# The last layer norm of a mixture-of-experts block: row means from a column product, both tiles summed in PSUM, the samples' last steps on GpSimd

## The diff under test

The sums over the columns of the old rows (`sums_y`, up to the block before the last) are taken by ScalarE during the last block, into `total`. The last block's own row sums come as a product of `sel_q[1]` with the one-column sum of `yq[1]`; `less`, minus the mean, is built from both. TensorE sums both tiles in PSUM, bank by bank: an identity product of the old rows, then `own_rows`. ScalarE squares each bank with the bias `less`, and VectorE reads each bank after ScalarE has. The sample rows' four last steps are on GpSimd.

```diff
-    ln2, squares, centred = [ring[:, s] for s in own[0:2]], ring[:, own[3]], ring[:, own[4]]
+    ln2, centred = [ring[:, s] for s in own[0:2]], [ring[:, s] for s in own[3:5]]
     ends = Taker(arena, own[2] * SLOT, (own[2] + 1) * SLOT)
     yq, sel_q = [ends(CHUNK), ends(CHUNK)], [ends(T_WIDE), ends(T_WIDE)]
-    shares, total, less, spread_of = ends(2, 8), ends(2, 4), ends(2), ends(2)
+    shares, total, less, spread_of = ends(2, 8), ends(2), ends(2), ends(2)
+    parts, less_old, y_total = ends(2, 4), ends(2), ends(1)
...
+            pool.wait_ge(S["f_lnq"], 128)
+            pool.wait_ge(S["f_smv"], 1)
+            pool.wait_ge(S["f_dev"], 1)
+            pool.tensor_scalar(acc_s, acc_s, s_nmean, None, ALU.add).then_inc(S["f_sm"], 1)
+            pool.wait_ge(S["f_sm"], 1)
+            pool.tensor_tensor(acc_s, acc_s, ln_rows[:, 0, :], ALU.mult).then_inc(S["f_sm"], 1)
+            pool.wait_ge(S["f_sm"], 2)
+            pool.wait_ge(S["f_srs"], 1)
+            pool.tensor_scalar(acc_s, acc_s, s_rstd, None, ALU.mult).then_inc(S["f_sm"], 1)
+            pool.wait_ge(S["f_sm"], 3)
+            pool.tensor_tensor(acc_s, acc_s, ln_rows[:, 1, :], ALU.add).then_inc(S["f_so"], 1)
...
+            def old_total(t):
+                A.activation(ye, sums_y[:, t], ACT.Copy, accum_out=total[:, t:t + 1]).then_inc(S["f_total"], 1)
...
+                    for t in (0, 1):
+                        act.wait_ge(S["d_paired"], 4 * t + 4)
+                        if t:
+                            act.wait_ge(S["f_total"], 1)
+                        old_total(t)
...
-            A.copy(yq[1], ps[:, 4, :]).then_inc(S["f_y"], 1)
+            A.activation(yq[1], ps[:, 4, :], ACT.Copy, accum_out=y_total).then_inc(S["f_y"], 1)
...
-            def totals(t):
+            act.wait_ge(S["f_total"], 2)
+
+            def deviation(t):
                 for c in range(4):
+                    if t and c == 2:
+                        act.wait_ge(S["f_var"], 1)
+                        A.activation(s_rstd, ps[:, 7, 1:2], ACT.Sqrt, bias=r_("eps")).then_inc(S["f_sstd"], 1)
                     chunk = slice(c * CHUNK, (c + 1) * CHUNK)
-                    act.wait_ge(S["f_add" if t == 0 else "f_comb"], c + (1 if t == 0 else 3))
-                    src = sums_y[:, 0, chunk] if t == 0 else ps[:, SUM_BANK + c, :]
-                    A.activation(squares[:, chunk] if t == 0 else sums_y[:, 1, chunk], src, ACT.Copy, accum_out=total[:, t, c:c + 1]).then_inc(S["f_total"], 1)
-                act.wait_ge(S["f_total"], 4 * t + 4)
-                A.activation(shares[:, t, 0:4], total[:, t, :], ACT.Copy, scale=-1.0 / D, accum_out=less[:, t:t + 1]).then_inc(S["f_less"], 1)
-
-            def deviation(t):
-                act.wait_ge(S["f_less"], t + 1)
-                A.activation(squares, sums_y[:, t], ACT.Square, bias=less[:, t:t + 1], accum_out=spread_of[:, t:t + 1]).then_inc(S["f_sq"], 1)
-                act.wait_ge(S["f_sq"], t + 1)
-                A.activation(rstd[:, t:t + 1], spread_of[:, t:t + 1], ACT.Sqrt, scale=1.0 / D, bias=r_("eps")).then_inc(S["f_std"], 1)
-
-            totals(0)
+                    act.wait_ge(S["f_comb"], 4 * t + c + 2)
+                    A.activation(ye[:, chunk], ps[:, 4 * t + c, :], ACT.Square, bias=less[:, t:t + 1], accum_out=parts[:, t, c:c + 1]).then_inc(S["f_sq"], 1)
+                act.wait_ge(S["f_sq"], 4 * t + 4)
+                A.activation(shares[:, t, 0:4], parts[:, t, :], ACT.Copy, scale=1.0 / D, accum_out=spread_of[:, t:t + 1]).then_inc(S["f_var_t"], 1)
+                act.wait_ge(S["f_var_t"], t + 1)
+                A.activation(rstd[:, t:t + 1], spread_of[:, t:t + 1], ACT.Sqrt, bias=r_("eps")).then_inc(S["f_std"], 1)
+
+            act.wait_ge(S["f_less"], 1)
             deviation(0)
             act.wait_ge(S["f_mean"], 1)
-            A.activation(s_nmean, ps[:, 1, 0:1], ACT.Copy, scale=-1.0).then_inc(S["f_dev"], 1)
+            A.activation(s_nmean, ps[:, 7, 0:1], ACT.Copy, scale=-1.0).then_inc(S["f_dev"], 1)
             act.wait_ge(S["f_dev"], 1)
             A.activation(s_dev, s_mv[:, 0:1], ACT.Square, bias=s_nmean).then_inc(S["f_dev"], 1)
-            totals(1)
-            act.wait_ge(S["f_var"], 1)
-            A.activation(s_rstd, ps[:, 1, 1:2], ACT.Sqrt, bias=r_("eps")).then_inc(S["f_sstd"], 1)
             deviation(1)
...
             def less_mean(t):
-                v.wait_ge(S["f_less"], t + 1)
-                if t == 0:
-                    v.wait_ge(S["f_ln"], 32)
-                else:
-                    v.wait_ge(S["f_o"], 2)
-                v.scalar_tensor_tensor(centred, sums_y[:, t], less[:, t:t + 1], ln2[0], ALU.add, ALU.mult).then_inc(S["f_sub"], 1)
+                for c in range(4):
+                    chunk = slice(c * CHUNK, (c + 1) * CHUNK)
+                    v.wait_ge(S["f_comb"], 4 * t + c + 2)
+                    v.wait_ge(S["f_sq"], 4 * t + c + 1)
+                    last = v.scalar_tensor_tensor(centred[t][:, chunk], ps[:, 4 * t + c, :], less[:, t:t + 1], ln2[0][:, chunk], ALU.add, ALU.mult)
+                last.then_inc(S["f_sub"], 1)
 
             def normed(t):
                 v.wait_ge(S["f_std"], t + 1)
                 v.wait_ge(S["f_sub"], t + 1)
                 for half in (0, 1):
                     cols = slice(half * D // 2, (half + 1) * D // 2)
-                    v.scalar_tensor_tensor(sums_y[:, t, cols], centred[:, cols], rstd[:, t:t + 1], ln2[1][:, cols], ALU.mult, ALU.add).then_inc(S["f_o"], 1)
-
+                    v.scalar_tensor_tensor(sums_y[:, t, cols], centred[t][:, cols], rstd[:, t:t + 1], ln2[1][:, cols], ALU.mult, ALU.add).then_inc(S["f_o"], 1)
+
+            v.wait_ge(S["f_total"], 2)
+            done.link(v.tensor_scalar(less_old, total, -1.0 / D, None, ALU.mult))
+            v.wait_ge(S["f_lin"], 1)
+            v.scalar_tensor_tensor(less, ps[:, 6, 0:2], -1.0 / D, less_old, ALU.mult, ALU.add).then_inc(S["f_less"], 1)
             v.wait_ge(S["f_comb"], 1)
-            for c in range(4):
-                chunk = slice(c * CHUNK, (c + 1) * CHUNK)
-                v.tensor_tensor(sums_y[:, 0, chunk], sums_y[:, 0, chunk], ps[:, c, :], ALU.add).then_inc(S["f_add"], 1)
-            v.wait_ge(S["f_comb"], 2)
-            done.link(v.tensor_tensor(acc_s, acc_s, ps[:, SAMPLE_BANK, :], ALU.add))
+            done.link(v.tensor_tensor(acc_s, acc_s, ps[:, 7, :], ALU.add))
             done.link(v.bn_stats(s_stat, acc_s))
             v.bn_aggr(s_mv, s_stat).then_inc(S["f_smv"], 1)
+            v.wait_ge(S["f_ln"], 32)
+            v.wait_ge(S["f_less"], 1)
             less_mean(0)
             normed(0)
             less_mean(1)
-            v.wait_ge(S["f_lnq"], 128)
             v.wait_ge(S["f_sstd"], 1)
-            v.reciprocal(s_rstd, s_rstd)
-            done.link(v.scalar_tensor_tensor(acc_s, acc_s, s_nmean, ln_rows[:, 0, :], ALU.add, ALU.mult))
-            v.scalar_tensor_tensor(acc_s, acc_s, s_rstd, ln_rows[:, 1, :], ALU.mult, ALU.add).then_inc(S["f_so"], 1)
+            v.reciprocal(s_rstd, s_rstd).then_inc(S["f_srs"], 1)
             normed(1)
...
             def last_sums():
                 pe.wait_ge(S["f_y"], 1)
 
-                def second_sum(c):
-                    pe.matmul(ps[:, SUM_BANK + c, :], ident, sums_y[:, 1, c * CHUNK:(c + 1) * CHUNK], start=True, stop=False)
-
-                for c in range(4):
-                    last = own_rows(c, 1, 0, c, True)
-                last.then_inc(S["f_comb"], 1)
-                second_sum(0)
-                pe.wait_ge(S["f_add"], 1)
-                own_samples(SAMPLE_BANK, 1).then_inc(S["f_comb"], 1)
-                for c in range(1, 4):
-                    second_sum(c)
-                for c in range(4):
-                    own_rows(SUM_BANK + c, 1, 1, c, False).then_inc(S["f_comb"], 1)
-                pe.wait_ge(S["f_add"], 2)
-                pe.wait_ge(S["f_smv"], 1)
-                pe.matmul(ps[:, 1, 0:1], same, s_mv[:, 0:1], start=True, stop=True).then_inc(S["f_mean"], 1)
-                pe.wait_ge(S["f_dev"], 2)
-                pe.matmul(ps[:, 1, 1:2], same, s_mv[:, 1:2], start=True, stop=False)
-                pe.matmul(ps[:, 1, 1:2], same, s_dev, start=False, stop=True).then_inc(S["f_var"], 1)
+                for t in (0, 1):
+                    last = pe.matmul(ps[:, 6, t:t + 1], sel_q[1][:, t * P:(t + 1) * P], y_total, start=True, stop=True)
+                last.then_inc(S["f_lin"], 1)
+                own_samples(7, 1).then_inc(S["f_comb"], 1)
+                for t in (0, 1):
+                    for c in range(4):
+                        bank = 4 * t + c
+                        if bank == 6:
+                            pe.wait_ge(S["f_less"], 1)
+                        if bank == 4:
+                            pe.wait_ge(S["f_smv"], 1)
+                            pe.matmul(ps[:, 7, 0:1], same, s_mv[:, 0:1], start=True, stop=True).then_inc(S["f_mean"], 1)
+                        if bank == 6:
```

(32 more changed lines are left out.)

## The program it belongs to

```python
def _post_block(x, feats, w_o, ln1_g, ln1_b, moe, ln2_g, ln2_b):
    h = _layer_norm(DEEPNORM_ALPHA * x + feats @ w_o, ln1_g, ln1_b)
    return _layer_norm(DEEPNORM_ALPHA * h + _hmoe(h, *moe), ln2_g, ln2_b)
```

## The kernel as it stood

| what | before |
|---|---|
| median of 3 runs | 1653.22 us (1653.11 to 1659.95) |
| the profiled execution | 1652.81 us, span 1651.0 us |
| TensorE matmul busy | 1359.7 us (82%) |
| VectorE busy | 591.1 us (36%) |
| ScalarE busy | 281.1 us (17%) |
| GpSimd busy | 89.4 us (5%) |
| data moved | 591.24 MB, mean 358 GB/s |
| chain that ended last | DMA 40%, TensorE 23%, VectorE 1%, ScalarE 1% |

### Profiler output for the unedited kernel

One profiled execution on the slowest core, in us unless ns is written; L12 is line 12 of the kernel. 1 busy time (PEld: TensorE's weight loads), 2 busy tenths in 40 slices (PEclk: granted clock), 3 DMA queues, 4 the chain that ended last, 5 costly groups with the idle time before them and its releaser, 6 DMA issues.

```text
span 1651.0 us, 24641 instructions
## 1 busy us (share of the span) xinstructions
PE 1359.7 (82%) x10641; PEld 846.8 (51%) x10641; DVE 591.1 (36%) x1263; ACT 281.1 (17%) x659; POOL 89.4 (5%) x112
## 2 busy tenths in 40 slices
PE   8999999999998799986865877668787576686675
PEld 6887888888865577742322333223332232232332
DVE  2845567687686121283401212012030120120125
ACT  0022301201364010131010111101111011011113
POOL 1220011010232000010000000000000000000000
PEclk9999999999999899998888989888898788797798
DMA  9985486897699898469999999999999999999996
GB/s 347 378 280 196 158 287 223 300 336 262 248 378 423 304 290 328 153 262 415 427 428 426 428 420 426 428 426 427 399 429 426 428 426 428 427 425 428 426 427 254
DMA packets 139874, 591.24 MB, mean 358 GB/s; under 512 B 9056, under 2 KB 98672, under 8 KB 106864
## 3 DMA queue, kind: packets, MB, share of 16 engines
q1 hardware_dynamic: 122624, 497.70, 75.8%
q0 software_dynamic: 10432, 75.82, 11.8%
q10 hardware_dynamic: 6704, 16.08, 2.5%
HBM read 580.54 MB, written 17.45 MB: 362 GB/s over the span
## 4 chain that ended last, share of the span: by engine, by line
DMA 40%; PE 23%; DVE 1%; ACT 1%; issue 0%; DVEq 0%; SPq 0%
DMA arena<-in_w_up 38%; PE ps L2188 9%; PE ps L2129 7%; PE ps L2206 3%; PE ps L2157 2%; DMA arena<-in_w_down 1%; DMA arena<-in_w_o 1%; PE ps L2163 1%; PE ps L2120 1%; ACT arena L1663 1%; PE ps L2215 0%; PE ps L2116 0%; PE ps L2344 0%; PE ps L2248 0%; ACT arena L1731 0%
## 5 line engine op out<-in xcount | busy, mean ns | idle before, releaser
L2188 PE MATMUL ps<-arena 128*32 128x256 f32 x4352 | 343.5, 486 | 239.3 <-DMA arena<-in_w_up 237.7
L2188 PEld LDWEIGHTS ps<-arena 128*32 128x32 f32 x4352 | 185.2, 138 | 412.1 <-issue 366.5
L687 PE MATMUL ps<-arena 128*128 128x264 f32 x1600 | 365.5, 386 | 0.4 <-ACT arena L382 0.4
L687 PEld LDWEIGHTS ps<-arena 128*128 128x128 f32 x1600 | 299.8, 190 | 50.4 <-issue 1.7
L1922 DVE TENSOR_TENSOR arena<-arena,ps 64x256 f32<-64x256 f32 x34 | 14.4, 425 | 480.9 <-ACT arena L1667 480.9
L2129 PE MATMUL ps<-arena 128*128 128x264 f32 x512 | 121.3, 395 | 6.8 <-PEq L2413 4.8
L2206 PE MATMUL ps<-arena 128*32 128x512 f32 x1088 | 124.1, 595 | 0.6 <-ACT arena L1671 0.4
L2129 PEld LDWEIGHTS ps<-arena 128*128 128x128 f32 x512 | 97.4, 193 | 29.8 <-issue 11.2
L1667 ACT ACTIVATE arena<-ps 64x256 f32<-64x256 f32 x34 | 12.8, 375 | 571.8 <-PE ps L2188 571.8
L2157 PE MATMUL ps<-arena 128*32 128x512 f32 (+1 forms) x816 | 98.5, 595 | 1.0 <-DVE arena L1871 1.0
L1680 ACT COPY arena<-ps 32x512 f32<-32x512 f32 x128 | 73.7, 576 | 134.2 <-PE ps L2206 122.4
(11 more groups left out here) (483 smaller groups left out, 1093.0 us busy)
## 6 DMA issues: line engine op xcount, KB each, us to landing
arena<-in_w_gate SPq DMA_DIRECT2D x60, 2048.0 KB, 31.1
arena<-in_w_up SPq DMA_DIRECT2D x60, 2048.0 KB, 34.1
arena<-in_w_down SPq DMA_DIRECT2D x59, 2048.0 KB, 31.3
arena<-in_w_in SPq DMA_DIRECT2D x50, 1024.0 KB, 10.3
arena<-in_w_o SPq DMA_DIRECT2D x16, 1024.0 KB, 11.1
arena<-in_w_down SPq DMA_DIRECT2D x10, 1024.0 KB, 31.1
arena<-in_w_up SPq DMA_DIRECT2D x8, 1024.0 KB, 33.4
arena<-in_w_gate SPq DMA_DIRECT2D x8, 1024.0 KB, 27.4
```

Source lines behind the costliest of these rows:

```text
L687: last = pe.matmul(ps[:, n % 2, 0:T], ring[:, slot, k, cols], x[:, k, :], start=(k == 0), stop=(k == KT - 1))
L2188: last = pe.matmul(ps[BS * q:BS * q + BS, 0, 0:CHUNK // 2], xs[:, kk * 4 + i, :], w[:, at:at + CHUNK // 2], start=(k == 0), stop=(k == KT ...
```

## Timing with the edit

The edit hardly moved the run time (+0.45%).

| what | before | after |
|---|---|---|
| median, us (all runs) | 1653.11 (1652.78 to 1659.95, 7 runs) | 1662.11 (1660.42 to 1665.35, 7 runs) |
| ratio to before | | 1.0045, 95% interval 1.0032 to 1.0059 |
| the profiled execution, us | 1652.81 | 1660.82 |
| its span, us | 1651.0 | 1659.0 |
| start of ScalarE's copy of the last expert output out of PSUM, us | 1630.17 | 1630.13 |

A forecast was written before the change was run, and what follows sets the result against it. Expert weights bound the kernel up to the tail, then TensorE: from 1630.9, products and samples (0.5, 1.0, 13.8, 0.9) fill the last bank at 1647.1; 0.8 + 0.8 more put final products 3.4 us later: 1656.6 us, 8 in 10 between 1651.6 and 1659.6.

The forecast's parts named there:

- nothing before the tail moves: Up to the last expert's output: the weights set the time, and the old rows' sums moved to about 1616 to 1621 cost nothing.
- the alternated products don't overlap: TensorE in the tail: a full-array product between two row-group products prevents overlap, 13.8 us for eight banks against 5.7 before.
- The rival: TensorE's tail products overlap, a bank takes near 1.15 us, VectorE sets the pace: 1652.2 us; no chance of its own given.
- 0.86 + 0.86 = 1.72 us a bank: TensorE's tail banks: identity product plus row-group product, two passes each at near 0.43 us a pass; 13.8 us for eight.
- the second term: GpSimd's last two sample steps, beside the final products, end just about when those start and add nothing or some tenths.

## Looking back

### Why the prediction was wrong in size and right in direction

The forecast was 1656.6 us, 3.4 us slower; the measured median was 1662.11 against 1653.11, outside the range of 1651.6 to 1659.6. The ratio of 1.0045 (1.0032 to 1.0059) means some 7 us. Below, the tail is the stretch from ScalarE's copy of the last expert output to the end, and the final products are VectorE's last two operations on a tile.

**The main cause of the loss.** In each of eight PSUM banks TensorE now makes an identity product over all 128 rows of its array and then one over a group of 32 rows. Before, four such row-group products ran side by side, 8 passes in 1.14 us. Alternated, each product takes 1.05 us alone, eight banks take 16.7 us, and the last bank is full 19.87 us after the last expert output starts to be copied. With the row-group products put side by side again and nothing else changed, the tail from that copy to the end fell from 28.87 to 22.72 us (20.83 before the change), and the kernel took 1.0007 of the time before (0.9993 to 1.0021). About half of these 6.15 us are the turns from one shape of product to the other (3.05, shown below); the rest, by subtraction, is that the row-group products no longer run side by side, which the forecast had counted.

**Right: nothing before the tail moves.** The weights' last long wait was 34.51 us before and 34.82 after, and the last copy starts at 1630.17 and 1630.13. The old rows' sums, moved a block earlier, ran at 1615.88 and 1618.81 while ScalarE had nothing else to do.

**Right: the alternated products don't overlap.** The rival, that they overlap, a bank takes 1.15 us and the end comes a microsecond early, is out: 2.10 us a bank.

**Wrong, the step that failed: "0.86 + 0.86 = 1.72 us a bank".** The 0.43 us a pass came from a run of six identity passes, all of one shape. A product that follows one of another shape costs 0.19 us more, and here nearly every product does. With the row-group products replaced by products over all rows, in the same order and banks, each took 0.86 us instead of 1.05, the last bank was full 2.92 us sooner and the tail became 3.05 us shorter. That is the 2.9 us by which the last bank was late (forecast 1647.1, measured 1650.0; eight banks 13.8 forecast, 16.7 measured). It could be read before the change, in the chain of waits (L2344 is the identity product, L2248 the samples):

```profile
1631.95 1.06 PE ps L2344 x2
1633.01 0.99 PE ps L2248 x8
1634.00 2.77 PE ps L2344 x6
```

A single identity product after row-group products took 1.06 us, and six identity passes after the samples' products 2.77, which is 0.19 more than 6 x 0.43.

**Wrong, the second term: GpSimd's last steps for the sample rows, beside the final products, "add nothing or some tenths".** They added 1.5 us. VectorE's pairs of final products took 3.98 and 2.91 us beside them instead of 2.48, and GpSimd's scaling step 2.65 us beside VectorE, so that the samples' stores were issued at 1655.9, after all others. With the steps on VectorE, in a gap where it waited, both pairs took 2.48 us, and from tile 1's final products to the end it took 5.65 us instead of 7.18. The mistake was to price each engine's work as if it ran alone. Of the 1.5 us, 1.07 are what GpSimd's scaling step took beyond the 1.58 of its other step of that kind; the rest, as an estimate, is that its two steps would be longer than VectorE's pair even so (1.58 + 1.26 against 2.48), which the forecast had not added up. The Trainium skill, "SBUF — State Buffer", section "Who interferes with whom", states that a VectorE instruction with two SBUF inputs contends with a GpSimd instruction that reads SBUF, since the second input comes through a shared interface. The final products have two such inputs, and the trace agrees: 1.28 us each without GpSimd at work, up to 2.32 with it.

The two misses, 2.9 + 1.5 = 4.4 us, are nearly all of the distance between the forecast's end (3.4 us later than before) and the profiled one (8.0 later). The other 0.2 lie between the last full bank and tile 1's final products: 1.6 us forecast, 1.82 measured.

**What was left out of the forecast.** It did not ask what the change would be worth without these costs. With both undone the tail was 21.31 us, still 0.5 above the kernel before, and the time 1.0012 of it (0.9991 to 1.0033): work was taken from VectorE and ScalarE for tile 0, but tile 1's banks come last, and VectorE's reading of them from PSUM in four pieces took 3.0 us where one operation had taken 2.35. That these pieces are what eats the gain is read from the chain and wasn't tried apart.

### What to carry to other kernels

Keep products of one shape together: products over groups of rows are cheap side by side and dear one by one between full-array products, both by the lost parallel work and by what each change of shape costs (0.19 us here). Before a pass time is multiplied, look in the trace for a product that follows one of another shape. Before steps go to GpSimd, look at what VectorE does in the same microseconds: here an operation of VectorE with two inputs from SBUF slowed GpSimd's and was slowed by it (1.28 us became up to 2.32, 1.58 became 2.65). Work put into a gap of VectorE's own can be cheaper.

### What the runs showed of the hardware

- A change between full-array and row-group products cost 0.19 us each (1.05 against 0.86 us for a product of two passes of 512 columns), at a granted clock of 1.00. A weight load took 0.19 us as well; between products of one shape it started under a running product (0.24 us after the load before), at a change only as that product ended (0.76 us after it).
- A final product of VectorE took 1.28 us alone and up to 2.32 us beside GpSimd, and GpSimd's add or subtract with a scalar, or scaling, of 128x512 float32 took either 1.58 us or 2.65 to 2.67 us beside VectorE. The 1.07 us between the two are near one undisturbed final product, as if GpSimd had waited for one. The Trainium skill, "SBUF — State Buffer", section "Who interferes with whom", calls the sharing of the port pair an exclusive lock. A lock held for as long as a recorded operation lasts doesn't fit the changed kernel: GpSimd's scaling step ran from 1651.90 to 1654.55, and VectorE's pair was done at 1654.73, 0.18 us later, where a second final product that had waited for GpSimd would have needed 1.28. So part of the work ran at the same time; for what part of an operation one engine holds up the other, no run shows. The order in the records doesn't settle who waits either: GpSimd's step took 1.58 us when it began 0.02 us before VectorE's, 2.65 when it began 0.08 us after it, and yet 2.67, in the kernel with full-array products, when it began 0.01 us before it. No run varied the order alone.
